# Inverse roots of the key and output norms: square root and reciprocal in place of logarithm and exponential

### What is the reference?

```python
def _rmsnorm(x, g):
    xf = x.astype(jnp.float32)
    y = xf * lax.rsqrt(jnp.mean(xf * xf, axis=-1, keepdims=True) + EPS)
    return (y * g.astype(jnp.float32)).astype(x.dtype)

def _l2norm(x):
    return x * lax.rsqrt(jnp.sum(x * x, axis=-1, keepdims=True) + EPS)
...
    o1 = _rmsnorm(o1, gla_norm).reshape(B, L, GLA_WIDTH) * jax.nn.silu(r1.astype(f32))
...
    q2 = _l2norm(q2.reshape(B, L, GDN_HEADS, GDN_DK)) * (GDN_DK ** -0.5)
    k2 = _l2norm(k2.reshape(B, L, GDN_HEADS, GDN_DK))
...
    o2 = (_rmsnorm(o2, gdn_norm) * jax.nn.silu(z2.astype(f32).reshape(B, L, GDN_HEADS, GDN_DV)))
```

### What does the change do?

The logarithm becomes a square root on ScalarE; the exponential on ScalarE goes, and with it its semaphore; VectorE takes the reciprocal in place before it multiplies. VectorE waits for the roots of the pieces that it reads (3 of 5 for the queries, all 5 for the keys).

```diff
             def out_log(which, n):
...
-                act.activation(squares(which, i), bank(SUM_BANK[which][n], cols=NH * ROWS[i]), ACT.Ln,
+                act.activation(squares(which, i), bank(SUM_BANK[which][n], cols=NH * ROWS[i]), ACT.Sqrt,
                                bias=eps[:, 0:1], scale=1.0 / P).then_inc(on_ln, 1)
-
-            def out_inverse(which, n):
-
-                act.wait_ge(on_ln, TILES * which + n + 1)
-                v = squares(which, ORDER[which][n])
-                act.activation(v, v, ACT.Exp, scale=-0.5).then_inc(on_inv, 1)
...
                 for m in range(5):
                     act.wait_ge(l2_sum, m + 1)
-                    act.activation(l2sq[:, 512 * m:512 * (m + 1)], bank(m % 3), ACT.Ln,
+                    act.activation(l2sq[:, 512 * m:512 * (m + 1)], bank(m % 3), ACT.Sqrt,
                                    bias=eps[:, 0:1]).then_inc(l2_ln, 1)
-                act.wait_ge(l2_ln, 5)
-                for s_ in range(2):
-                    v = l2sq[:, NH * NT * s_:NH * NT * (s_ + 1)]
-                    act.activation(v, v, ACT.Exp, scale=-0.5).then_inc(l2_ln, 1)
                 out_norm(0)
...
                     v3 = squares(which, i).rearrange("p (a b) -> p a b", b=R)
-                    dve.wait_ge(on_inv, TILES * which + n + 1)
+                    dve.wait_ge(on_ln, TILES * which + n + 1)
+                    own.after(dve.reciprocal(v3, v3))
+                    own.settle()
                     own.after(dve.tensor_tensor(v3, v3, heads(3 + i, P, R), ALU.mult))
...
                 inv = l2sq[:, :].rearrange("p (a b) -> p a b", b=NT)
-                dve.wait_ge(l2_ln, 6)
+                dve.wait_ge(l2_ln, 3)
+                own.after(dve.reciprocal(inv[:, 0:NH, :], inv[:, 0:NH, :]))
+                own.settle()
                 dve.scalar_tensor_tensor(qkvc[:, 0:NH, :], qkvc[:, 0:NH, :], float(P) ** -0.5,
                                          inv[:, 0:NH, :], ALU.mult, ALU.mult)
-                dve.wait_ge(l2_ln, 7)
+                dve.wait_ge(l2_ln, 5)
+                own.after(dve.reciprocal(inv[:, NH:2 * NH, :], inv[:, NH:2 * NH, :]))
+                own.settle()
                 own.after(dve.tensor_tensor(qkvc[:, NH:2 * NH, :], qkvc[:, NH:2 * NH, :],
                                             inv[:, NH:2 * NH, :], ALU.mult))
```

More of the change, by code:

```diff
@@ L375, in hybrid_trunk @@
         on_ln = lsem("on_ln")
-        on_inv = lsem("on_inv")
         o_ready = lsem("o_ready")
@@ L785, in out_norm @@
                     out_log(which, n)
-                for n in range(TILES):
-                    out_inverse(which, n)
             act.wait_ge(x_loaded, 48)
@@ L955, in _ @@
                         out_log(1, 0)
-                out_inverse(1, 0)
-                out_inverse(1, 1)
                 out_square(1, 2)
                 out_log(1, 2)
-                out_inverse(1, 2)
                 def softmax(step):
```

### Where does the old version spend its time?

How to read it: one execution, slowest core, us unless ns; L and a number is a source line. 1 busy time by engine, 2 the same in 40 slices (tenths; PEclk the granted TensorE clock), 3 DMA queues, 4 the chain that set the end, 5 groups by cost and what they waited for, 6 DMA issues and landing times.

```text
span 2529.7 us, 22316 instructions
## 1 busy us (share of the span) xinstructions
PE 2153.1 (85%) x6968; PEld 1219.1 (48%) x6968; DVE 1449.7 (57%) x3604; ACT 692.8 (27%) x1641; POOL 1317.8 (52%) x1385
## 2 busy tenths in 40 slices
PE   7998889889878977789789988898898788777897
PEld 5667665444334433335456676654443344333344
DVE  1347336656676766676314363366666767666653
ACT  3233323222222331223222333232222223312332
POOL 1103125666777677777101131266767767777771
PEclk9998999999889989899899889999998899988898
DMA  7320079999999999999263200799999999999992
GB/s 227 101 83 22 22 258 328 406 404 407 409 409 409 399 409 409 409 409 407 107 196 117 67 22 22 265 330 405 404 406 409 409 409 409 409 407 409 408 403 109
DMA packets 260983, 761.97 MB, mean 301 GB/s; under 512 B 26972, under 2 KB 91412, under 8 KB 260860
## 3 DMA queue, kind: packets, MB, share of 16 engines
q0 software_dynamic: 188480, 686.97, 69.2%
q1 hardware_dynamic: 72380, 73.50, 9.1%
HBM read 751.66 MB, written 8.72 MB: 301 GB/s over the span
## 4 chain that ended last, share of the span: by engine, by line
PE 47%; DMA 26%; POOL 11%; DVE 7%; issue 7%; ACT 3%; SPq 0%; DVEq 0%; ACTq 0%; POOLq 0%
PE ps L1669 46%; DMA arena<-in_peer_u_dram,idx_u 25%; POOL arena L706 6%; POOL arena L712 5%; DVE arena L1274 2%; DMA wring<-in_w_in_dram 1%; ACT arena L1083 1%; PE ps L1685 0%; DVE xn L1609 0%; DVE arena L1534 0%; ACT xn L981 0%; DVE wgt L1282 0%; DVE arena L1547 0%; POOL arena L635 0%; DMA h<-in_x_sample_dram 0%
## 5 line engine op out<-in xcount | busy, mean ns | idle before, releaser
L1669 PE MATMUL ps<-arena 128*128 128x512 f32 (+5 forms) x3736 | 1418.3, 534 | 282.1 <-ACT arena L1083 257.5
L1669 PEld LDWEIGHTS ps<-arena 128*128 128x128 f32 (+3 forms) x3736 | 663.1, 203 | 982.6 <-issue 916.4
L1274 DVE CUSTOM_DVE_ANT_0 arena<-arena,ps 128x1024 f32<-128x1024 f32 x640 | 780.0, 1221 | 528.3 <-DMA arena<-in_peer_u_dram,idx_u 508.0
L712 POOL DMA_INDIRECT arena<-in_peer_v_dram,idx_u x640 | 605.5, 946 | 298.4 <-PE ps L1669 154.9
L706 POOL DMA_INDIRECT arena<-in_peer_u_dram,idx_u x640 | 606.6, 948 | 274.1 <-issue 178.2
L1669 PE MATMUL ps<-aT,wring 128*128 128x320 f32 (+2 forms) x1344 | 368.2, 429 | 13.6 <-PE ps L1669 5.5
L1076 ACT ACTIVATE gelu<-hid 128x4 f32<-128x4 f32 x160 | 32.9, 206 | 1103.4 <-DVE hid L1274 1103.4
L1669 PEld LDWEIGHTS ps<-aT,wring 128*128 128x128 f32 x1344 | 253.2, 196 | 135.2 <-issue 44.3
L1669 PE MATMUL ps<-wring,aT 128*128 128x256 f32 (+1 forms) x960 | 226.1, 390 | 3.9 <-ACT aT L1048 2.6
L1669 PEld LDWEIGHTS ps<-wring,aT 128*128 128x128 f32 (+1 forms) x960 | 179.1, 190 | 56.4 <-issue 27.1
L1083 ACT ACTIVATE arena<-ident,wgt 128x128 f32<-128x128 f32 x512 | 163.4, 390 | 74.0 <-DVE wgt L1282 72.8
(11 more groups left out here) (296 smaller groups left out, 1406.8 us busy)
## 6 DMA issues: line engine op xcount, KB each, us to landing
wring<-in_w_in_dram SPq DMA_DIRECT2D x28, 1024.0 KB, 5.8
wring<-in_w_peer_q_dram SPq DMA_DIRECT2D x18, 1024.0 KB, 11.9
arena<-in_peer_u_dram,idx_u POOLq DMA_INDIRECT x640, 13.3
arena<-in_peer_v_dram,idx_u POOLq DMA_INDIRECT x640, 13.2
wring<-in_w_out_dram SPq DMA_DIRECT2D x8, 1024.0 KB, 5.0
wring<-in_w_ple_gate_dram SPq DMA_DIRECT2D x8, 1024.0 KB, 17.4
arena<-in_state_gdn_dram POOLq DMA_DIRECT2D x2, 2048.0 KB, 18.7
out_dram<-arena POOLq DMA_DIRECT2D x2, 2048.0 KB, 11.8
```

The lines of the kernel that those rows point to most:

```text
L712: pool.indirect_dma_start(vrow[:, n % G, :], None, v_l, bass.IndirectOffsetOnAxis(ap=at, axis=0)).then_inc(v_loaded[n % G], 16)
L1274: dve.tensor_tensor_reduce(out=urow[:, n % G, :], in0=urow[:, n % G, :], in1=x_bank, scale=1.0, scalar=0.0, op0=ALU.mult, op1=ALU.add, acc ...
L1669: return pe.matmul(out, lhsT, rhs, start=start, stop=stop, skip_group_check=True)
```

### What were the times without the change?

| | before |
|---|---|
| median of 3 runs, us | 2527.02 |
| profiled execution, us | 2531.19 |
| its span, us | 2529.7 |
| granted TensorE clock, mean | 0.929 |
| PE busy, us (share) | 2153.1 (85%) |
| DVE busy, us (share) | 1449.7 (57%) |
| ACT busy, us (share) | 692.8 (27%) |
| POOL busy, us (share) | 1317.8 (52%) |

### What was expected?

No engine saturated in token mixing; a chain of waits across TensorE, VectorE and GpSimd bounds it. Key norms +17.5, GLA +10.5, delta +9, table load -1.28: +36 us a layer, +72 for two, predicting 2600 us (2570 to 2622).

### What happened to the run time?

Run time went up by 2.3%.

The kernel became slower: 2589.13 us median (2585.84 to 2593.09, 8 runs) against 2530.64 us (2526.74 to 2537.15, 8 runs), a ratio of 1.023 with a 95% interval of 1.0215 to 1.0246, so 58 us more, inside the predicted range of 2570 to 2622. The profiled execution took 2586.12 us, with a span of 2584.6 us.

The account below looks back on a forecast made before the run.

Parts of the forecast that it names:

- one set of 1280 columns: VectorE's reciprocals in token mixing: an estimated 8 to 11.5 us a set, reckoned at 10.5, four sets a layer.
- key norms, up to the first sample-state addition: Two sets before the sample-state additions, less 1.8 us GpSimd slack and a product shortened from 3.2 to 1.5: about +17.5 us.
- GLA norm, up to the transposes behind it: At the GLA output norm VectorE is itself the path, so one whole set counts: +10.5 us a layer.
- GDN norm, up to the first tile's mean square: Delta output norm: VectorE's 1.24 us wait for the exponential goes, TensorE has little slack: about +9 us a layer.
- table load ahead of the first tile's root: One ScalarE table load on the chain, 1.28 us, goes in each layer.
- slower TensorE clock after longer pauses: TensorE may run at a lower clock after the longer pauses: a few us more, outside the layer sum.
- one layer: Sum of the norm terms and the saved table load in one layer's token mixing: +36 us, +72 for two.
- the price of a column: VectorE reciprocal: 9 ns over a plain operation for one column, 6 ns each further one, so 6 to 9 ns a column.
- The other side of the prediction: Reciprocal streams a column per ns: four sets cost 6 us a layer against 3 to 5 saved, near 2526 us; faster 0.03, within 0.3% 0.05.

### Why was the prediction right, and where its sizes were off?

**The main cause.** A reciprocal on VectorE costs 6.3 ns a column, 8.15 us for 1280 columns, where a plain product of that size takes 1.49 us; four sets of 1280 columns went into each layer, 33.2 us, and 32.7 us of it stand on the chain of waits of the first layer's mixing. The kernel went from 2530.64 to 2589.13 us. With a multiplication by 1.0 in place of each reciprocal, and all else of the change kept (roots scaled to stay small), it took 2531.66 us, against 2529.43 for the kernel before beside it.

**Term by term, in the first layer's trace** (us). GLA and GDN are the two token mixers, gated linear attention and gated delta rule; the key norms are those of the queries and keys of GDN, the GLA and GDN norms those of the mixers' outputs. The sample-state additions are VectorE's next work behind the key norms, the transposes TensorE's next behind the GLA norm, the first tile's mean square VectorE's first step behind the output projection, and the gathers are GpSimd's reads of expert rows in the channel mixer, which follows the mixing. Apart from the first line, "measured" is by how much the work behind a step starts later than in the kernel before, less the delay that it had ahead of the step:

| step of the prediction | predicted | measured |
|---|---|---|
| one set of 1280 columns | 10.5 | 8.15 in one piece, 8.45 in three |
| key norms, up to the first sample-state addition | +17.5 | +13.46 |
| GLA norm, up to the transposes behind it | +10.5 | +8.67 |
| GDN norm, up to the first tile's mean square | +9 | +8.94 |
| table load ahead of the first tile's root | -1.28 | -1.09 |
| slower TensorE clock after longer pauses | "a few us" for the whole kernel, in no layer's sum | 1.27 at the transposes, 3.25 inside the GDN term |
| one layer | +36 | +31.4 up to the first gather |

**Where it was right.** VectorE's program order put the reciprocals between links of the chain, and ScalarE's savings were off it. The key norms' +13.46 is two reciprocals (16.3) less what the product beside GpSimd gave back (3.20 to 1.49) and the shorter pause ahead of the first addition (1.80 us for GpSimd before, 0.60 behind VectorE's own product after). ScalarE lost 25.3 us of work in all, but of its saved table loads only one a layer had been on the chain, and of its exponentials only a wait of 1.24 us at the last GDN tile.

**Where a size was off: the price of a column.** The prediction took 9 ns more for a one-column reciprocal than for a plain operation, and 6 ns for each further column, and reckoned with about 8 (10.5 us for 1280). The 9 ns say nothing of a column; the 6, the slope from one column to three, was the price (6.26 measured). That the slope came out so well was partly luck. It rests on 12 ns between two small instructions, and other reciprocals of one column in the same trace took 148, 155 and 158 ns in place of 164. The one at 155 ns is as fast as the plain operation against which the prediction set its 164:

```profile
L1235 DVE RECIPROCAL esum<-esum 128x1 f32<-128x1 f32 x40 | 6.2, 155 | 0.0
```

Four sets at 10.5 us, where they took 8.15 and 8.45, made the sum 8.8 us a layer too dear. TensorE's lower clock, which the sum of a layer left out, gave 4.5 us of that back, so that 36 stands against 31.4: two misses of opposite sign, and their cancelling is luck.

**Right in sum, for other reasons: the GDN norm.** The +9 were 10.5 us of reciprocals less the saved wait. Measured were 7.2 us on VectorE (8.45 - 1.24); TensorE's next work was only 5.7 us late, so it had had 1.5 us of slack, where the prediction reckoned with little. The other 3.25 us came because the two instruction groups after TensorE's wait of 4.6 us ran at a granted clock of 0.58, not 1.00 (7.95 us where they had taken 4.70). So +8.94 against +9 is in part luck.

**The other side of the prediction.** It also reckoned a case in which a column costs 1 ns, with 6 us of reciprocals a layer against 3 to 5 saved, and put the time near 2526 us, unchanged or just faster. By its own numbers this is 1 to 3 us a layer slower, 2529 to 2533 us; with the multiplication by 1.0, whose four sets took 5.7 us a layer, the kernel measured 2531.66.

**The whole.** The first layer's shift is 31.4 us, the second's from its key norms to its first gather 30.0 us, in all 61.4, and the span is 54.9 us longer. The other 6.5 us came back in the two stretches from the gathers on, 3.2 and 3.3 us (that is, in the channel mixers); repeated runs of one kernel differ by as much (2526.74 to 2537.15 before), so what gave them back stays open.

**The parts, run alone.** With only the key norms changed the kernel took 2554.78 us, with only the output norms 2565.76 us, against 2529.43: 25.4 and 36.3 us, which add up to the whole. With the same reciprocals but 640 query columns and one GLA tile put into waits of VectorE, it took 2569.06 us beside 2589.07 for the whole change, and the first sample-state addition started at 201.44 us, not 206.12: a reciprocal costs what of it lies on the chain, not its busy time.

The Trainium skill, "VectorE: DVE Perf Modes", section "First, the fixed hardware budget", says that a reciprocal runs as an iterated division with a repeat count of 8. The trace fits an operation that repeats (8.15 us against 1.49 for a product of the same columns); how often it repeats, no run here shows.

### What carries over to other kernels?

Price an operation by the slope between two sizes of it that lie far apart, and not by one small instance: a one-column reciprocal at 148 to 164 ns looks like any other small instruction, and the 12 ns that two more columns seemed to cost are less than that scatter. Before work moves from one engine to another, see which of the two is on the chain in that stretch; here ScalarE's saving of 12.7 us a layer was worth about 2, and VectorE's 33 us a layer came out almost whole as time (31.4 and 30.0 us). If a costly operation has to stay on the engine of the chain, look in its timeline for waits that it fits into: 7.5 us a layer moved there, 15 in all, gave back some 20 us of 59.

### What did the runs show of the hardware that was not expected?

- Beside GpSimd's 128x1024 products, two-input products and plain passes on VectorE can become slow, and reciprocals do not. A 1280-column product took 3.20 us beside GpSimd and 1.49 alone, a multiplication by 1.0 took 2.53 and, alone in the first layer, 0.83; the reciprocal took 8.15 beside GpSimd and 8.14 after it, and GpSimd's own product fell from 3.19 to 1.91 us when VectorE ran a reciprocal beside it. Which of two begins first matters: the product of the queries, which began at 185.97 us, 0.02 us ahead of GpSimd's first, took 1.49 us, and the product of the keys, which began at 187.38 while GpSimd's ran to 189.15, took 3.20. This fits the later of the two waiting for the other, and not both slowing down; no run here tests it.
- After waits of 9.76 and 4.62 us TensorE came back at granted clocks of 0.50 and 0.58: 12 transposes took 2.76 us, not 1.49. In the first layer this added 4.5 us to what VectorE had lost, and the second has the same waits and lengths. The Trainium skill, "TensorE: Matmul & The Clock Gate", section "What's actually happening", says that an idle engine falls back to 1.2 GHz; the granted clock of 0.50 behind the longer of the two waits agrees. But the clock was also at 0.50 from 180 to 188 us in two profiles (the multiplication by 1.0, and one of the two with moved reciprocals) in which TensorE's row shows no wait in that stretch; what brought it there stays open.
- A logarithm and an exponential behind it each had a table load of 1.28 us. The Trainium skill, "ScalarE: Activation LUTs", section "Table sets: the hidden batching unit", has the two in one set, with one load; in this trace every such switch loaded: 16 of the 20 loads in the lines concerned were of these two (the other 4 stood ahead of the first tile's root, line 984), and with the square root 8 were left in all.
